# Split activations with 264 columns per K tile, and large buffers on multiples of 512 bytes

## The chip, the core and the metric

The kernel runs on one core of one Trainium2 chip, as one program. The metric is the device time of that core in microseconds, the median of three runs; a difference of 0.2% (5 us) is about what a measurement of this kernel can tell from none.

## What is computed

Two transformer-like blocks, one behind the other, on 256 tokens of width 2048, all in float32. Nearly all of the arithmetic is products of the activations with large weight matrices:

```python
# first block
h = rms(x) * (1 + scale1) + shift1;  z = h @ w_in                  # 2048 -> 4096
y = concat(s5_mixer(z_ssm), dilated_attention(q, k, v))
x = x + gate1 * (y @ w_out)                                         # 2048 -> 2048
h = rms(x) * (1 + scale2) + shift2
x = x + gate2 * ((silu(h @ w_ffn_gate) * (h @ w_ffn_up)) @ w_ffn_down)  # 2048 -> 5632 -> 2048
# second block, layer 0: attention over 256 tokens and 256 context tokens
z = modulate(x) @ w_in_attn;  z_ctx = modulate(ctx) @ w_in_attn
q, k, v from rms(c_q) @ wq_b, rms(c_kv) @ wkv_b, rope;  y = softmax(q k^T) v
x = layer_norm(alpha * x + gate * ((y * silu(g)) @ w_out_attn)) * g0 + b0
# layer 1: Fourier mixer
u, g = split(modulate(x) @ w_in_fourier)                            # 2048 -> 8192
x = layer_norm(alpha * x + gate * ((fft2(u).real * silu(g)) @ w_out_fourier)) * g1 + b1
```

The vectors shift, scale and gate come from silu(c) times further large matrices (w_ada, ada_w).

## The kernel before

Every weight matrix is read once from HBM, in units of two K tiles by 512 columns: `load` puts a unit (512 KB) into one of 8 slots of `raw`. ScalarE rounds it to the short float32r form (`high`, L191, into `whi`) and VectorE keeps what the rounding left off (`low`, L197, into `wlo`); both have 4 slots. The activations are split in the same way, into `hh` and `hl` (the normalised input of a product, 16 K tiles of 256 tokens each), `hidh` and `hidl` (the hidden activations of the feed-forward and the Fourier part), `ctxh` and `ctxl` (the context), `cqTh`, `cqTl`, `ckvTh`, `ckvTl` (the low-rank activations of the attention). A product is then three float32r matmuls: high by high, high by low, low by high.

TensorE works through the units in two forms. Each of its matmuls has its own weight load (LDWEIGHTS, the engine PEld in the profile), which reads the stationary operand, 128 columns or 512 bytes of every partition, while the matmul before it streams its moving operand.

- `multiply` (L208 to L210): tokens stay stationary (128 columns of `hh`, `hl`, `hidh`, ...), and 512 columns of `whi` or `wlo` move, which is 2048 bytes per partition. It serves the input projections, the output projections and the down projection of the hidden parts.
- `multiply_turned` (L220 to L222): 128 columns of `whi` or `wlo` stay, and the 256 tokens of one K tile of `hh` or `hl` move, 1024 bytes per partition. It serves the gate and up projections of the feed-forward, the input projection of the Fourier part and parts of the attention, so that its results come out with the hidden width on the partitions.

L2080 to L2082 are the turned form with `ctxh`, `ctxl` for one narrow stage. In a row of the profile the names behind the arrow are the moving operand, then the stationary one. Within a K tile, one stationary or moving tile follows the other with no wait; PE waits on semaphores only where a unit begins (`s_lo`).

The order of the work is written out by hand for each engine, with semaphores. The sync engine (SP) issues nearly all DMAs from one queue in program order; each load of `raw` waits until VectorE has used the slot (`s_lo`). `s_tp` counts the groups of transposes by which `xacc` (there it holds a normalised input) is turned into `hh`: 24 when the context is turned, 32 when the input of the attention is. After that, parts of `xacc` are free for other use.

Buffers are given out in the order of the `sb` calls, each behind the last; this is where the large ones begin in a partition, before the change (bytes, and the remainder by 512):

| buffer | begins at | by 512 |
|---|---|---|
| raw | 1152 | 128 |
| whi / wlo | 33920 / 50304 | 128 / 128 |
| hh / hl, each K tile 1024 bytes further | 91712 / 108096 | 64 / 64 |
| x / xacc | 124480 / 140864 | 64 / 64 |
| hidh / hidl | 175328 / 179424 | 224 / 224 |
| ctxh / ctxl | 191712 / 208096 | 224 / 224 |
| cqTh, cqTl, ckvTh, ckvTl | 197856 to 218336 | 224 |

## Time and profile before

| | |
|---|---|
| median of three runs | 2552.4 us (2551.64 to 2554.21) |
| the profiled execution, its own time | 2554.47 us |
| its span, first to last instruction | 2552.7 us |
| granted TensorE clock, mean of the span | 0.979 |
| PE busy / PEld busy | 2427.5 us (95%) / 2066.7 us (81%) |
| DVE, ACT, POOL busy | 1654.5, 1043.9, 221.0 us |
| chain that ended last, PE's share | 89% |
| DMA queue q1, share of 16 engines | 66.2%, 587.02 MB |

PE's busy time is a union of matmuls that overlap, so it says that the engine had work, not how fast it went. What a matmul costs in a stream is its pitch, the time from its start to the next one's start; it is read from the timeline as first start to last start, divided by the number of steps. A matmul row's own duration holds its way through the array as well, and is longer than its pitch.

### The profile page before, as it was taken

The page shows a single profiled execution, that of the slowest core. Times are in us where ns is not written, and L with a number is a line of the kernel's source. Part 1 is how long each engine was busy: PE and PEld are TensorE (multiplying, and loading weights), DVE is VectorE, ACT ScalarE, POOL GpSimd, SP SyncE. Part 2 cuts the span into 40 slices and gives each one's busy share as a digit, 9 for nine tenths or more (in the row PEclk, how much of TensorE's full clock was granted, in tenths as well). Part 3 has the DMA queues.
Part 4 walks back from the last instruction along what each step waited for, and adds up shares of the span by engine and source line. Part 5 has one row for each costly group of instructions (what it writes and reads, how often), then busy time and mean ns, then how long its engine had stood idle before and what let it go on. Part 6 is the DMA issues. An engine that isn't in the chain of part 4 may idle for free.

```text
span 2552.7 us, 37895 instructions
## 1 busy us (share of the span) xinstructions
PE 2427.5 (95%) x15430; PEld 2066.7 (81%) x15430; DVE 1654.5 (65%) x1869; ACT 1043.9 (41%) x1386; POOL 221.0 (9%) x200
## 2 busy tenths in 40 slices
PE   5899989989999999999999999999979999999995
PEld 1588765569888888998887888888768999999894
DVE  8655645457888888885776566555764575755557
ACT  2454764234333333333433454444433333333431
POOL 0139700010000000000011000000011000000000
PEclk9899999999999999999999999999989999999998
DMA  9845479958999999996553753333545585765551
GB/s 386 317 155 156 145 268 383 401 200 318 352 353 352 354 356 378 350 349 225 157 171 120 238 151 118 105 104 117 198 132 190 187 284 182 249 195 167 166 165 41
DMA packets 257583, 589.44 MB, mean 231 GB/s; under 512 B 20609, under 2 KB 29825, under 8 KB 256129
## 3 DMA queue, kind: packets, MB, share of 16 engines
q1 hardware_dynamic: 257408, 587.02, 66.2%
q8 instruction: 122, 2.00, 0.3%
q14 instruction: 53, 0.43, 0.0%
HBM read 584.85 MB, written 2.10 MB: 230 GB/s over the span
## 4 chain that ended last, share of the span: by engine, by line
PE 89%; DVE 4%; DMA 2%; ACT 2%; issue 1%; POOL 1%; SPq 0%; DVEq 0%; ACTq 0%
PE psum L208 13%; PE psum L210 12%; PE psum L220 12%; PE psum L209 12%; PE psum L221 12%; PE psum L222 12%; PE psum L292 3%; DMA start_slots<-in_w_ada 2%; PE psum L1881 1%; PE psum L2498 1%; DVE wlo L197 1%; PE psum L482 1%; PE psum L750 1%; PE psum L1895 1%; PE psum L877 1%
## 5 line engine op out<-in xcount | busy, mean ns | idle before, releaser
L197 DVE TENSOR_TENSOR wlo<-raw,whi 128x1024 fp32r<-128x1024 f32 (+2 forms) x728 | 881.2, 1225 | 570.5 <-ACT whi L191 565.6
L191 ACT CAST whi<-raw 128x1024 fp32r<-128x1024 f32 (+2 forms) x728 | 737.0, 1022 | 950.3 <-PE psum L222 496.3
L220 PE MATMUL psum<-hh,whi 128*128 128x256 f32 x2688 | 761.2, 283 | 5.0 <-DVE wlo L197 4.4
L221 PE MATMUL psum<-hh,wlo 128*128 128x256 f32 x2688 | 752.3, 280 | 0.0
L222 PE MATMUL psum<-hl,whi 128*128 128x256 f32 x2688 | 752.3, 280 | 0.0
L220 PEld LDWEIGHTS psum<-hh,whi 128*128 128x128 f32 x2688 | 509.2, 189 | 22.1 <-issue 11.2
L222 PEld LDWEIGHTS psum<-hl,whi 128*128 128x128 f32 x2688 | 511.1, 190 | 0.0
L221 PEld LDWEIGHTS psum<-hh,wlo 128*128 128x128 f32 x2688 | 507.1, 189 | 1.9 <-issue 1.0
L208 PE MATMUL psum<-whi,hh 128*128 128x512 f32 (+1 forms) x720 | 293.2, 407 | 9.9 <-DVE wlo L197 6.7
L210 PE MATMUL psum<-whi,hl 128*128 128x512 f32 (+1 forms) x720 | 281.9, 392 | 0.0
L209 PE MATMUL psum<-wlo,hh 128*128 128x512 f32 (+1 forms) x720 | 280.3, 389 | 0.0
L208 PE MATMUL psum<-whi,hidh 128*128 128x512 f32 x608 | 247.4, 407 | 12.7 <-DVE wlo L197 10.6
L210 PE MATMUL psum<-whi,hidl 128*128 128x512 f32 x608 | 242.9, 400 | 0.0
L209 PE MATMUL psum<-wlo,hidh 128*128 128x512 f32 x608 | 242.8, 399 | 0.0
L373 DVE SCALAR_TENSOR_TENSOR powers<-araw,cond,powers 128x1024 f32<-128x1024 f32 x150 | 192.3, 1282 | 8.4
L208 PEld LDWEIGHTS psum<-whi,hh 128*128 128x128 f32 x720 | 136.8, 190 | 61.0 <-issue 23.2
L210 PEld LDWEIGHTS psum<-whi,hl 128*128 128x128 f32 x720 | 136.4, 190 | 30.2
L209 PEld LDWEIGHTS psum<-wlo,hh 128*128 128x128 f32 x720 | 136.9, 190 | 28.2 <-issue 1.9
L208 PEld LDWEIGHTS psum<-whi,hidh 128*128 128x128 f32 x608 | 115.9, 191 | 51.0 <-issue 21.9
L470 POOL TENSOR_TENSOR rstd<-ms,mhalf 128x2 f32<-128x2 f32 x5 | 6.5, 1290 | 1601.5 <-DVE ms L455 707.6
L210 PEld LDWEIGHTS psum<-whi,hidl 128*128 128x128 f32 x608 | 115.6, 190 | 28.3
L209 PEld LDWEIGHTS psum<-wlo,hidh 128*128 128x128 f32 x608 | 116.0, 191 | 27.0 <-issue 0.7
(384 smaller groups left out, 2299.6 us busy)
## 6 DMA issues: line engine op xcount, KB each, us to landing
araw<-in_ada_w SPq DMA_DIRECT2D x128, 512.0 KB, 6.4
raw<-in_w_in_fourier SPq DMA_DIRECT2D x128, 512.0 KB, 3.9
raw<-in_w_ffn_gate SPq DMA_DIRECT2D x88, 512.0 KB, 9.1
raw<-in_w_ffn_up SPq DMA_DIRECT2D x88, 512.0 KB, 7.6
raw<-in_w_ffn_down SPq DMA_DIRECT2D x88, 512.0 KB, 9.9
raw<-in_w_in_attn SPq DMA_DIRECT2D x88, 512.0 KB, 4.4
araw<-in_w_ada SPq DMA_DIRECT2D x80, 512.0 KB, 7.6
start_slots<-in_w_ada SPq DMA_DIRECT2D x64, 512.0 KB, 8.2
```

The source lines that it names most:

```text
L191: nc.scalar.copy(whi[:, u % SPLITS, 0:kn, 0:w], raw[:, u % RING, 0:kn, 0:w]).then_inc(s_hi, 1)
L197: nc.vector.tensor_tensor(wlo[:, u % SPLITS, 0:kn, 0:w], raw[:, u % RING, 0:kn, 0:w], whi[:, u % SPLITS, 0:kn, 0:w].bitcast(F32), ALU.subt ...
L208: nc.tensor.matmul(o, ah[:, kt + k, a], h, start=(kt + k == first_kt), stop=False)
L209: nc.tensor.matmul(o, ah[:, kt + k, a], lw, start=False, stop=False)
L210: ins = nc.tensor.matmul(o, al[:, kt + k, a], h, start=False, stop=(kt + k == last_kt))
L220: nc.tensor.matmul(o, h, hh[:, kt + k], start=(kt + k == 0 and f % 2 == 0), stop=False)
L221: nc.tensor.matmul(o, lw, hh[:, kt + k], start=False, stop=False)
L222: ins = nc.tensor.matmul(o, h, hl[:, kt + k], start=False, stop=(kt + k == KT - 1 and f % 2 == 1))
L292: ins = nc.tensor.matmul(psum[32 * g:32 * g + 32, SET_BANKS[st][0]], condz[:, vectors - 1, kt, 3 - pi:35 - pi], slot(2 * r + e)[0][:, half ...
L373: ins = nc.vector.scalar_tensor_tensor(out=acc, in0=w, scalar=s, in1=acc, op0=ALU.mult, op1=ALU.add)
L482: ins = nc.tensor.transpose(psum[:, banks[r % 2], j * S + t * P:j * S + t * P + P], xn[:, t, kt * P:(kt + 1) * P], ident[:])
L750: ins = nc.tensor.matmul(psum[:, 4 + b, 32 * g:32 * g + 32], W[:, ri, 16 * b + g].rearrange("p i c -> p (i c)"), cpad[:, ri, 16 * b + g], ...
```

## The change

`hh` and `hl` get rows of 264 columns per K tile, of which 256 are used, so each K tile begins 1056 bytes behind the one before, and not 1024: by 512 the starts are 0, 32, 64, ..., 480 for the 16 K tiles. `fill` moves `raw` and everything behind it to a multiple of 512; `cond_windows` and `h32` move behind the small buffers, `pad` goes, `fill_2` is new, and `pool_scan_tmp` shrinks to make room. `wqk` (two rows of norm weights) no longer has a buffer of its own: it lies in a part of `xacc`, so its DMAs wait for `s_tp` at 32.

```diff
--- before.py
+++ after.py
@@ -109,6 +109,7 @@
         return stack.enter_context(nc.sbuf_tensor(name, shape, dt))
 
 
+    fill = sb(ctx, "fill", [P, 96])
     raw = sb(ctx, "raw", [P, RING, 2, CW])
     a1 = ExitStack()
     start_slots = sb(a1, "start_slots", [P, 8, 2 * CW])
@@ -116,14 +117,12 @@
     whi = sb(ctx, "whi", [P, SPLITS, 2, CW], F32R)
     wlo = sb(ctx, "wlo", [P, SPLITS, 2, CW], F32R)
     araw = sb(ctx, "araw", [P, 4, 2, CW])
-    condz = sb(ctx, "cond_windows", [P, 2, KT, 35])
-    pad = sb(ctx, "pad", [P, 16])
     powers = sb(ctx, "powers", [P, 2, CW])
     a1 = ExitStack()
     pre = sb(a1, "ssm_preparation", [P, 16 * CW])
     a1.close()
-    hh = sb(ctx, "hh", [P, KT, S], F32R)
-    hl = sb(ctx, "hl", [P, KT, S], F32R)
+    hh = sb(ctx, "hh", [P, KT, S + 8], F32R)[:, :, 0:S]
+    hl = sb(ctx, "hl", [P, KT, S + 8], F32R)[:, :, 0:S]
     x = sb(ctx, "x", [P, TT, D])
     xacc = sb(ctx, "xacc", [P, TT, D])
     ident = sb(ctx, "ident", [P, P])
@@ -142,7 +141,6 @@
 
     psum = ctx.enter_context(nc.psum_tensor("psum", [P, 8, CW], F32))
 
-    h32 = sb(ctx, "h32", [P, 2, 2, S])
     aim2 = sb(ctx, "aim2", [P, 2, 2, PAIRS])
     msq = sb(ctx, "msq", [P, TT, 16])
     rqk = sb(ctx, "rqk", [P, TT, 16])
@@ -153,13 +151,16 @@
     d4 = sb(ctx, "skip_columns", [P, PAIRS])
     sel = sb(ctx, "select", [P, 2, 32])
     onez = sb(ctx, "ones_window", [P, 64])
+    condz = sb(ctx, "cond_windows", [P, 2, KT, 35])
+    fill2 = sb(ctx, "fill_2", [P, 88])
+    h32 = sb(ctx, "h32", [P, 2, 2, S])
 
 
     m = ExitStack()
     proj = sb(m, "proj", [P, TT, 4096])
     kt4 = sb(m, "kt4", [P, PAIRS, P])
     bt_x = sb(m, "bt_x", [P, 16, P])
-    ptmp = sb(m, "pool_scan_tmp", [P, 900])
+    ptmp = sb(m, "pool_scan_tmp", [P, 784])
     m.close()
     row1 = proj[:, 1, 1024:3072]
 
@@ -2004,7 +2005,6 @@
     g3.close()
     ckvTh = sb(g2, "ckvTh", [P, 4, 512], F32R)
     ckvTl = sb(g2, "ckvTl", [P, 4, 512], F32R)
-    wqk = sb(g2, "wqk", [P, 2, HD])
     st6 = sb(g2, "st6", [P, 8, 6])
     mv6 = sb(g2, "mv6", [P, 6, 2])
     ms6 = sb(g2, "ms6", [P, 30])
@@ -2016,6 +2016,7 @@
     qp = xaf[:, 0:768].rearrange("p (t n) -> p t n", t=TT)
     kvp = xaf[:, 768:2816].rearrange("p (t n) -> p t n", t=4)
     kT2 = xaf[:, 2816:3328]
+    wqk = xaf[:, 3840:4096].rearrange("p (q e) -> p q e", q=2)
     qT2 = xaf[:, 3328:3840].rearrange("p (h s) -> p h s", h=2)
     prob2 = arawf[:, 0:1024].rearrange("p (t s) -> p t s", t=TT)
     pT2 = arawf[:, 1024:2048].rearrange("p (k s) -> p k s", k=4)
@@ -2867,6 +2868,7 @@
         sp.wait_ge(s_tp, 24)
         sp.dma_start(rope_a[:], dram["rope_a"].rearrange("(t p) n -> p t n", p=P)).then_inc(s_ropes, 16)
         sp.dma_start(rope_b[:], dram["rope_b"].rearrange("(t p) n -> p t n", p=P)).then_inc(s_ropes, 16)
+        sp.wait_ge(s_tp, 32)
         sp.dma_start(wqk[:, 0], dram["q_norm_b_2"][0].partition_broadcast(P)).then_inc(s_ropes, 16)
         sp.dma_start(wqk[:, 1], dram["k_norm_b_2"][0].partition_broadcast(P)).then_inc(s_ropes, 16)
         ain_sp(sp)
```

After it the large buffers begin here:

| buffer | begins at | by 512 |
|---|---|---|
| raw | 1536 | 0 |
| whi / wlo | 34304 / 50688 | 0 / 0 |
| hh / hl, each K tile 1056 bytes further | 87552 / 104448 | 0 / 0, then 32 more per K tile |
| x / xacc | 121344 / 137728 | 0 / 0 |
| hidh / hidl | 177024 / 181120 | 384 / 384 |
| ctxh / ctxl | 193408 / 209792 | 384 / 384 |
| cqTh, cqTl, ckvTh, ckvTl | 199552 to 220032 | 384 |

No matmul, vector operation or DMA is added or taken away, and none changes its place on its engine. On the SP queue, behind the loads of the context and ahead of those of the attention's input projection, stood before:

```order
L185 DMA raw<-in_w_in_attn 128x2x128 [waits unit_low] x8
L2868 DMA araw<-in_rope_a 128x2x128 [waits turned]
L2869 DMA cond_windows<-in_rope_b 128x2x256
L2870 DMA wqk<-in_q_norm_b 128x128
L2871 DMA wqk<-in_k_norm_b 128x128
L185 DMA raw<-in_w_in_attn 128x2x512 [waits unit_low] x8
L185 DMA raw<-in_w_in_attn 128x2x256 [waits unit_low]
```

and now:

```order
L186 DMA raw<-in_w_in_attn 128x2x128 [waits unit_low] x8
L2869 DMA araw<-in_rope_a 128x2x128 [waits turned]
L2870 DMA cond_windows<-in_rope_b 128x2x256
L2872 DMA xacc<-in_q_norm_b 128x128 [waits turned]
L2873 DMA xacc<-in_k_norm_b 128x128
L186 DMA raw<-in_w_in_attn 128x2x512 [waits unit_low] x8
L186 DMA raw<-in_w_in_attn 128x2x256 [waits unit_low]
```

The wait named `turned` is `s_tp`; the second one is new, and every later load of the queue stands behind it. The destination of the two norm rows is now named `xacc`. The other difference in the programs is that accesses to two K tiles of `hh` or `hl` at once have become two runs of 256 columns, where they were one of 512.

## Rows read from the trace of the kernel before

**Rows 1.** The page: busy times, and the chain that ended last.

```profile
PE 2427.5 (95%) x15430; PEld 2066.7 (81%) x15430; DVE 1654.5 (65%) x1869; ACT 1043.9 (41%) x1386; POOL 221.0 (9%) x200
...
PE 89%; DVE 4%; DMA 2%; ACT 2%; issue 1%; POOL 1%; SPq 0%; DVEq 0%; ACTq 0%
```

**Rows 2.** Windows: stretch, its us, PE busy, granted clock, DMA share, GB/s.

```profile
0.00:100.00 100.00, 64.96 (x448) 0.96 1.00 394
900.00:1100.00 200.00, 200.00 (x1432) 1.00 0.96 355
2100.00:2300.00 200.00, 200.00 (x1425) 1.00 0.63 205
```

**Rows 3.** Timeline of PE: start us, duration; turned form, first and last of 21.

```profile
599.83 0.28 PE L220 MATMUL psum<-hh,whi 128*128 128x256 f32 x1
...
602.10 0.28 PE L222 MATMUL psum<-hl,whi 128*128 128x256 f32 x1
```

**Rows 4.** Timeline of PE, turned form later, first and last of 21.

```profile
1199.73 0.28 PE L222 MATMUL psum<-hl,whi 128*128 128x256 f32 x1
...
1202.09 0.28 PE L221 MATMUL psum<-hh,wlo 128*128 128x256 f32 x1
```

**Rows 5.** Line L220: the two stretches, then the run; count, min/median/max ns.

```profile
L220 PE MATMUL psum<-hh,whi x7: 276/276/276, 599.8 to 601.9; 128*128 128x256 f32 x7
L220 PE MATMUL psum<-hh,whi x7: 281/281/281, 1199.9 to 1202.0; 128*128 128x256 f32 x7
L220 PE MATMUL psum<-hh,whi x2688: 276/281/683, 557.0 to 2469.6; 128*128 128x256 f32 x192
```

**Rows 6.** Timeline of PE, multiply with hh stationary, first and last of 19.

```profile
1859.80 0.39 PE L210 MATMUL psum<-whi,hl 128*128 128x512 f32 x1
...
1863.92 0.39 PE L210 MATMUL psum<-whi,hl 128*128 128x512 f32 x1
```

**Rows 7.** Timeline of PE, multiply with hidh stationary, first and last of 21.

```profile
1334.68 0.40 PE L208 MATMUL psum<-whi,hidh 128*128 128x512 f32 x1
...
1339.37 0.39 PE L210 MATMUL psum<-whi,hidl 128*128 128x512 f32 x1
```

**Rows 8.** Line L210, by stationary buffer: count, min/median/max ns.

```profile
L210 PE MATMUL psum<-whi,hl x720: 307/392/628, 110.6 to 1874.9; 128*128 128x512 f32 x172, 128*128 128x320 f32 x8
L210 PE MATMUL psum<-whi,hidl x608: 391/397/632, 650.0 to 2531.1; 128*128 128x512 f32 x152
L210 PE MATMUL psum<-whi,ctxl x64: 392/398/632, 1348.5 to 1403.1; 128*128 128x512 f32 x64
L210 PE MATMUL psum<-whi,ckvTl x64: 392/396/400, 1553.1 to 1753.4; 128*128 128x512 f32 x64
```

**Rows 9.** Timeline of PE, turned form with ctxh moving, first and last of 9.

```profile
1409.92 0.28 PE L2080 MATMUL psum<-ctxh,whi 128*128 128x256 f32 x1
...
1410.88 0.28 PE L2082 MATMUL psum<-ctxl,whi 128*128 128x256 f32 x1
```

**Rows 10.** Timeline of PE: full float32 matmuls of 256 and of 64 columns.

```profile
1582.12 1.89 PE L2498 MATMUL psum<-araw,xacc 128*128 128x256 f32 x8
...
199.84 2.06 PE L815 MATMUL psum<-proj,bt_x 128*128 128x64 f32 x17
```

**Rows 11.** Timeline of the SP queue where the wait moves.

```profile
1397.79 0.47 SPq L2870 DMA_DIRECT2D wqk<-in_q_norm_b  x1
1398.30 0.43 SPq L2871 DMA_DIRECT2D wqk<-in_k_norm_b  x1
1398.81 0.40 SPq L185 DMA_DIRECT2D raw<-in_w_in_attn  x1
```

**Rows 12.** Timeline of PE, last transposes that raise the turned count.

```profile
1403.33 0.60 PE L482 MATMUL psum<-ident,xacc 128*128 128x128 f32 x4
```

**Rows 13.** Loads of raw from 1398 to 1412.5 us, time to landing.

```profile
DMA to landing us min/median/max: 3.5/5.4/7.4
```

**Rows 14.** Timeline: the cast of the first unit behind the wait, and its matmul.

```profile
1409.09 2.95 ACT L191 CAST whi<-raw 128x1024 fp32r<-128x1024 f32 x3 [0.31 <-PE psum L2082]
...
1411.54 0.47 PE L208 MATMUL psum<-whi,hh 128*128 128x512 f32 x1 [0.38 <-DVE wlo L197]
```

## Prediction, made before the result

> **What bounds the kernel.** I read the page first, then the windows, then the timeline of TensorE at single matmuls. On the page PE has work for 2427.5 of 2552.7 us, and 89% of the chain that ended last is PE's [rows 1]; between 900 and 1100 us, and again between 2100 and 2300 us, it is busy in all of the 200 us at a granted clock of 1.00, which is the 2.4 GHz level [rows 2]. So the time is, nearly everywhere, a number of matmuls times the pitch from one start to the next, and the reader is to look for pitches that differ where the shape does not.
>
> In the turned form (256 columns) the 20 steps from 599.83 to 602.10 us give 2.27/20 = 113.5 ns [rows 3], and the 20 from 1199.73 to 1202.09 give 118.0 ns [rows 4]: the same line, shape, buffers and clock, at two levels. The two go with durations of 276 and 281 ns, and the median over the run is 281, so more than half of the matmuls stand at the slow level [rows 5]; I put it at 60%, a mean pitch of 0.4 x 113.5 + 0.6 x 118.0 = 116.2 ns. In `multiply` (512 columns) the pitch is 4.12/18 = 228.9 ns with hh and hl stationary [rows 6] and 4.69/20 = 234.5 ns with hidh and hidl [rows 7]. The moving operand is whi or wlo both times; what differs is that hh lies 64 bytes and hidh 96 bytes from whi, by 512. The medians for the context and the low-rank buffers, which lie like hidh, are 396 to 398 ns against 392 for hl [rows 8]. So where the stationary operand lies goes with 5.6 ns a matmul, and the place of buffers can matter.
>
> How much is to be had? 256 columns at 2.4 GHz are 106.7 ns and 512 are 213.3 ns. A full float32 matmul of 256 columns shows (1.89 - 0.38)/7 = 216 ns a record, with no loss beyond 3 ns over 512 array cycles [rows 10]. The 64-column one still takes (2.06 - 0.275)/16 = 112 ns, so a weight load with its matmul does not come faster than that there. These are my floors: 216 ns and 112 ns.
>
> **The change, part by part.** Nothing is added or removed; four things can cost or give.
>
> Stationary operands of the hidden parts, context and low-rank key part. From hidh, ctxh and ckvTh on line 208 there are 608 + 64 + 64 matmuls, on three lines, each as often, 2208 [rows 8]. Their distance from whi goes from 96 bytes to 384, a multiple of 128. The nearest row is hh's, whose distance is a multiple of 64: I take its 228.9 ns. 2208 x 5.6 ns = -12 us. Ends: -2208 x 18.5 = -41 us at the floor of 216 ns, and +12 us if the new distance costs once more what the old one does.
>
> The turned form. 3 x 2688 = 8064 matmuls [rows 5]. The moving operand now begins 32 bytes further for every K tile, that is, after every 12 matmuls, while whi and wlo begin at multiples of 512. A slow level that holds through hundreds of equal matmuls needs the two streams to stand alike each time; with the start moving, I expect it to hold for a smaller share: 1 ns less in the mean, 115.2 ns, -8 us. Ends: all at the fast level, -2.7 x 8064 = -22 us, or at the floor of 112, -34 us; upward, the pitch that stands in the row with ctxh moving, 0.96/8 = 120 ns [rows 9], +3.8 x 8064 = +31 us.
>
> `multiply` with hh stationary. 720 less the 32 narrow ones, times three: 2064 [rows 8]. The K tiles take all sixteen distances in turn. I take no change, with the ends -12.9 x 2064 = -27 us (floor) and +5.6 x 2064 = +12 us (all like hidh).
>
> The moved wait. The SP queue issued the norm rows at 1397.79 and 1398.30 us and the first load of the attention's input projection at 1398.81 [rows 11]. Now the rows wait for the last group of transposes, which starts at 1403.33 and lasts 0.60 us [rows 12]; with about 1 us for the two DMAs the first load goes out near 1405.0, and every later load of the queue stands behind it. A load there lands after 3.5 to 7.4 us, median 5.4 [rows 13], so near 1410.4; ScalarE wanted it at 1409.09, and PE's first matmul on it starts at 1411.54, after a wait on VectorE [rows 14]. That delay of about 1 us passes to PE: +1 us, ends 0 and +4. It happens once. The ring of 8 slots is then refilled while PE works on the first units.
>
> The two-run accesses. The casts and subtractions that write hh and hl in runs of 256 columns: taken at 0, since ACT is busy 41% and DVE 65% [rows 1] and PE hides them; if each cost 0.1 us more on the forty or so casts (eight for each of five normalised inputs) and the turned tiles stood on the path, +4 us.
>
> Sum: -12 - 8 + 0 + 1 + 0 = -19 us. The profiled execution takes 2554.47 us (span 2552.7), 2.1 us above the median of the three runs, 2552.4; -19 on the former is 2535.5, on the median 2533.
>
> A rule of the Trainium skill speaks against all but the wait. "TensorE: Matmul & The Clock Gate", in "Part 2: What happens when you issue a matmul", says that PE has two independent SBUF read ports, one for the streaming operand and one for LDWEIGHTS, so that loading the next weights takes no read bandwidth from the running matmul. By it the distance of the two buffers could not matter. The trace agrees in that loads and matmuls overlap, and not in that the pitch is 228.9 ns with one stationary buffer and 234.5 with another.
>
> **Rivals.**
>
> *The layout changes nothing.* The loss over the floor belongs to float32r streaming, and the levels come from chance in how a stretch begins. For it: 113.5 and 118.0 ns at one and the same layout [rows 3, 4]. Against it: 228.9 and 234.5 ns. Only the wait is left: +1, 2553 us. The port rule of the same page and section would give this one. Chance 0.13.
>
> *Every second K tile meets the worse relation.* If what makes hidh slow is that it begins 32 bytes off a multiple of 64 from whi, the padding gives this to every odd K tile of hh and hl, and only takes it away from the hidden parts. The turned form would have half its matmuls at the 120 ns of ctxh, which is off in the same way, and half at 116.2: +1.9 x 8064 = +15 us; `multiply` with hh +2.8 x 2064 = +6; hidden parts -12; wait +1. Sum +10 us, 2563 us, and 2574 if the hidden parts gain nothing. It decides from a mean turned pitch of about 116.7 ns upward, where the loss of the turned form and of hh eats the 12 us. For it: both buffers that are off by 32 are the slow ones [rows 7, 9]. Against it: two places are few, and the 120 ns were read in a short stretch between waits. Chance 0.30.
>
> *The rotation breaks the coupling.* The turned form all at 113.5 ns, -22 us, and all 512-column matmuls half way to the floor, at 222.4: -12.1 x 2208 = -27 and -6.5 x 2064 = -13 us; wait +1. Sum -61 us, 2491 us. Against it: the feed-forward stretch already has the DMA engines at a share of 0.96 and 355 GB/s, where the start of the kernel reaches 394 GB/s at 1.00 [rows 2], so a stretch there can get some 4 to 10% faster and not more, and the fast level has been seen with constant distances only. For it: no distance in the trace reaches the floor, and all of them are constant. Chance 0.20.
>
> **How the numbers follow.** The forecast, 2533 us with its own range 2518 to 2547, has 0.37. Faster by over 0.2% (5 us, about what a measurement of this kernel can tell) collects the forecast and the third rival, less a small part of the forecast's upper side: 0.55. The second rival and a part of the first's spread give 0.31 slower, and 0.14 stays for within 0.2%. For the range, the low end takes in the third rival and some of what is beyond it, 2480, and the high end the second with its worse form, 2574; the full bounds of the sum, about -100 and +60 us, would need every term at its end at once.
>
> **What would show it.** The timeline of the turned form: mean pitch below 116 over a stretch, and no stretch of hundreds of matmuls at 118. The medians of L210: hidl, ctxl and ckvTl at or below 392 ns. A pattern with 12 slow and 12 fast matmuls by turns would be the second rival. At about 1404 us the queue shows the norm rows, and PE's first L208 row behind the context waits about 1 us longer. The forecast is wrong if the median durations of L220 rise above 281, if those of hidl do not fall, or if a stretch of the feed-forward ends up waiting for loads of raw.

## The result, and the profile after

The changed kernel takes 2571.87 us (median of four runs, 2569.68 to 2575.47), the kernel before, beside it on the same chip, 2553.31 us (2551.64 to 2554.52). The ratio is 1.0075, with an interval of 1.0059 to 1.0091: slower by 19 us. The forecast was 2533 us, so its sign was wrong, by 39 us. The time lies outside the forecast's own range (2518 to 2547 us) and inside the wide one (2480 to 2574 us), near the upper end that the second rival had set.

The page of the changed kernel, busy times and the shares of the chain that ended last, to be read against [rows 1]:

```profile
PE 2443.1 (95%) x15430; PEld 2081.0 (81%) x15430; DVE 1652.6 (64%) x1869; ACT 1043.9 (41%) x1386; POOL 219.4 (9%) x200
...
PE 90%; DVE 4%; DMA 2%; ACT 1%; issue 1%; POOL 1%; SPq 0%; DVEq 0%; ACTq 0%
```

PE has the same 15430 matmuls and 15.6 us more busy time. DVE and ACT have no more than before, so the accesses in two runs of 256 columns cost nothing that can be seen. The span of the profiled executions grows by 15.2 us, from 2552.7 to 2567.9; the medians of all runs differ by 18.6. So the question is again one of pitch and not of waits.

The page's groups of instructions (count, busy us, mean ns of one, idle before and what ended it):

```profile
L221 PE MATMUL psum<-hh,whi 128*128 128x256 f32 x2688 | 767.5, 286 | 4.9 <-DVE wlo L198 4.4
```

The durations by line and buffer (count, then min/median/max ns), for [rows 5] and [rows 8]; the line numbers of the matmuls are one higher than before:

```profile
L221 PE MATMUL psum<-hh,whi x2688: 276/281/683, 556.5 to 2485.4; 128*128 128x256 f32 x192
...
L211 PE MATMUL psum<-whi,hl x720: 307/394/629, 108.1 to 1887.7; 128*128 128x512 f32 x172, 128*128 128x320 f32 x8
...
L211 PE MATMUL psum<-whi,hidl x608: 388/393/632, 653.8 to 2546.4; 128*128 128x512 f32 x152
...
L211 PE MATMUL psum<-whi,ctxl x64: 388/393/632, 1356.7 to 1411.1; 128*128 128x512 f32 x64
...
L211 PE MATMUL psum<-whi,ckvTl x64: 389/393/405, 1564.3 to 1764.9; 128*128 128x512 f32 x64
```

The stationary buffers of the hidden part fell as hoped, from 397 to 393 ns; `hl` rose from 392 to 394. For the turned line the median says nothing, 281 before and after: the median of a mixture of 276 and 281 does not move while the shares do. The pitch does. The timeline of PE in the changed kernel, start us and duration, two rows of the turned form with 18 steps between them:

```profile
1202.27 0.28 PE L222 MATMUL psum<-hh,wlo 128*128 128x256 f32 x1
...
1204.40 0.28 PE L222 MATMUL psum<-hh,wlo 128*128 128x256 f32 x1
```

2.13/18 = 118.3 ns, like the slow stretch of [rows 4]; but now there is no fast stretch to set against it. Single steps near 600 us, where before stood at 113.5 ns [rows 3], read 119, 121, 120, 120, 115, 117, 122, 120 ns. Over the whole run I took the mean of the step from each matmul's start to the next one's, without the longer steps in which a unit begins or something is waited for (above 131 ns at 256 columns, above 248 ns at 512):

| pitch, ns | matmuls | before | after | makes, us |
|---|---|---|---|---|
| turned form | 8064 | 116.13 | 118.25 | +17.1 |
| `multiply`, hh and hl stationary | 2064 | 229.3 | 232.6 | +6.8 |
| `multiply`, hidden, context, ckvT stationary | 2208 | 234.1 | 232.7 | -3.1 |
| `multiply`, cqT stationary, 384 columns | 144 | 173.6 | 175.9 | +0.3 |

That is +21 us. With the longer steps counted in, the sums of all steps are +17.6 us for the turned form, +5.0 for hh and hl stationary, -6.0 for hidden, context and ckvT stationary, +1.3 at the end of the context stage (the moved wait, below), and -2.7 for everything else: +15.2, the growth of the span. So the longer steps and the rest of the kernel take back some 6 us. That is not PE's slowness handed back by its waits: PE waited 22.3 us on VectorE's `wlo` in `multiply` before and 23.7 us after, longer by no more than the moved wait, while the wait for the first loads of `start_slots` fell from 33.8 to 31.9 us and was 35.2 us in the padding-only run below, so it varies by as much from one execution to the next.

The windows of the changed kernel (stretch, its us, busy time of PE, PEld, DVE, ACT and POOL, then clock, DMA share, GB/s) show no change of the clock, and no PE that waits for transfers, beside [rows 2]:

```profile
900.00:1100.00 200.00, 200.00 (x1443) 177.94 (x1442) 164.92 (x142) 76.07 (x76) 0.00 (x0) 1.00 0.96 361
2100.00:2300.00 200.00, 200.00 (x1381) 185.80 (x1381) 121.35 (x111) 75.05 (x81) 0.00 (x0) 1.00 0.66 214
```

The granted clock is 1.00, the level of 2.4 GHz, as before. The second stretch has 1381 matmuls in the 200 us where it had 1425: the stretches do not hold quite the same work, but PE is busy throughout in both.

And the moved wait, as the timeline shows it, on the SP queue and on PE (start us, duration, and in brackets the idle time ahead):

```profile
1405.40 0.47 SPq L2870 DMA_DIRECT2D cond_windows<-in_rope_b  x1
...
1412.01 0.34 SPq L2872 DMA_DIRECT2D xacc<-in_q_norm_b  x1
1412.39 0.43 SPq L2873 DMA_DIRECT2D xacc<-in_k_norm_b  x1
1412.87 8.34 SPq L186 DMA_DIRECT2D raw<-in_w_in_attn  x9
```

```profile
1411.38 0.60 PE L483 MATMUL psum<-ident,xacc 128*128 128x128 f32 x4
...
1420.96 0.47 PE L209 MATMUL psum<-whi,hh 128*128 128x512 f32 x1 [1.73 <-DVE wlo L198]
```

The norm rows leave 0.03 us after the last group of transposes has ended, the loads behind them; PE's wait grows from 0.38 us [rows 14] to 1.73. That is +1.3 us, once.

### The profile page after: what moved, and what is told of

It reads as the page before. It is cut to its first block, busy times and chain, and to the rows that moved or that the text cites. A ratio compares the mean times of both kernels' runs of the same rounds, so it can differ in the third digit from the quotient of the medians.

```text
span 2567.9 us, 37895 instructions
## 1 busy us (share of the span) xinstructions
PE 2443.1 (95%) x15430; PEld 2081.0 (81%) x15430; DVE 1652.6 (64%) x1869; ACT 1043.9 (41%) x1386; POOL 219.4 (9%) x200
## 4 chain that ended last, share of the span: by engine, by line
PE 90%; DVE 4%; DMA 2%; ACT 1%; issue 1%; POOL 1%; SPq 0%; DVEq 0%; ACTq 0%
PE psum L209 13%; PE psum L221 13%; PE psum L211 13%; PE psum L210 13%; PE psum L222 12%; PE psum L223 12%; PE psum L293 3%; DMA start_slots<-in_w_ada 2%; PE psum L1882 1%; PE psum L2499 1%; DVE wlo L198 1%; PE psum L483 1%; PE psum L751 1%; PE psum L1896 1%; PE psum L1899 1%
## 5 line engine op out<-in xcount | busy, mean ns | idle before, releaser
L210 PE MATMUL psum<-wlo,hh 128*128 128x512 f32 (+1 forms) x720 | 282.8, 393 | 0.0
L210 PE MATMUL psum<-wlo,hidh 128*128 128x512 f32 x608 | 240.8, 396 | 0.0
L209 PEld LDWEIGHTS psum<-whi,hh 128*128 128x128 f32 x720 | 136.7, 190 | 64.6 <-issue 24.6
L210 PEld LDWEIGHTS psum<-wlo,hh 128*128 128x128 f32 x720 | 136.8, 190 | 29.8 <-issue 1.9
L210 PEld LDWEIGHTS psum<-wlo,hidh 128*128 128x128 f32 x608 | 115.0, 189 | 26.1 <-issue 0.7
```

Source lines behind the costliest of these rows:

```text
L209: nc.tensor.matmul(o, ah[:, kt + k, a], h, start=(kt + k == first_kt), stop=False)
L210: nc.tensor.matmul(o, ah[:, kt + k, a], lw, start=False, stop=False)
```

## What the experiments showed

In what follows the *distance* is where an activation tile begins less where the tile of `whi` begins, by 256 bytes (the runs below show why by 256). All tiles of one constant-stride buffer have one distance. Before: hh and hl 192, hidden and context 96. After: hh and hl pass through 0, 32, ..., 224 twice in the 16 K tiles, hidden and context 128.

Sorted by that distance, the turned matmuls of the changed kernel have these mean pitches, and K tiles 256 bytes apart agree to 0.2 ns:

| distance | 0 | 32 | 64 | 96 | 128 | 160 | 192 | 224 |
|---|---|---|---|---|---|---|---|---|
| first 8 K tiles | 119.0 | 118.2 | 118.1 | 118.9 | 118.7 | 117.4 | 117.4 | 118.3 |
| last 8 K tiles | 119.1 | 118.3 | 118.1 | 118.9 | 118.6 | 117.5 | 117.2 | 118.3 |

### The distance by itself

A kernel of its own, with the reference's work left out, holds 16 activation buffers at the 16 places by 32 bytes and runs the two forms on each, equal buffers of weights, the same order of high and low parts:

```python
a = acts[n]                     # buffers acta, actb, ... each 32 bytes further from w
if form == 0:                   # turned: 256 columns of the activations move
    nc.tensor.matmul(psum[:, b, 0:256], w[:, int(hl), wk, 128 * f:128 * f + 128], a[:, int(m == 2)], ...)
else:                           # multiply: 512 columns of the weights move
    nc.tensor.matmul(psum[:, b], a[:, int(m == 2), 128 * t:128 * t + 128], w[:, int(hl), wk], ...)
```

> A kernel for itself that leaves all of the reference's work out. It runs float32r matmuls in groups of 24 in the turned form (256 columns moving, the weights stationary) and of 12 in the form of multiply (512 columns of weights moving), eight groups for each of sixteen activation buffers acta to actp, which lie 0, 32, ..., 480 bytes by 512 from the weights. Ahead of each group stands one short full float32 matmul of a different width, so that each group begins at another moment. Theory A1: the mean pitch and the durations depend on the distance and repeat after 256 bytes (acta as acti, actb as actj, and so on), lowest near 192 and 448 (actg, acto) for the turned form, where they reach 276 ns of duration (113.3 ns of pitch), highest near 0 and 256; range over the distances about 3 ns. Rival A2/A3: no dependence on the distance beyond 0.5 ns, all sixteen at the same mix of levels.

Its span is 808.4 us. The durations of the turned form at some of the places, by moving buffer (count, min/median/max ns, first and last start; acta is at 0, actc 64, actd 96, acte 128, actg 192, acti 256, acto 448):

```profile
L75 PE MATMUL psum<-acta,w x192: 277/283/367, 22.2 to 46.8; 128*128 128x256 f32 x192
...
L75 PE MATMUL psum<-actc,w x192: 276/276/365, 71.3 to 94.8; 128*128 128x256 f32 x192
...
L75 PE MATMUL psum<-actd,w x192: 277/282/367, 95.1 to 119.6; 128*128 128x256 f32 x192
...
L75 PE MATMUL psum<-acte,w x192: 274/281/367, 119.9 to 144.2; 128*128 128x256 f32 x192
...
L75 PE MATMUL psum<-actg,w x192: 276/276/366, 168.9 to 192.4; 128*128 128x256 f32 x192
...
L75 PE MATMUL psum<-acti,w x192: 277/283/365, 217.1 to 241.6; 128*128 128x256 f32 x192
...
L75 PE MATMUL psum<-acto,w x192: 276/276/366, 363.8 to 387.2; 128*128 128x256 f32 x192
```

The same 192 matmuls take 24.6 us from first to last start at 0, 23.5 at 64, 24.5 at 96, 24.3 at 128, 23.5 at 192; acti repeats acta and acto repeats actg. With the group beginnings left out the pitches are:

| distance | 0 | 32 | 64 | 96 | 128 | 160 | 192 | 224 |
|---|---|---|---|---|---|---|---|---|
| 256 columns, ns | 119.8 | 117.1 | 114.5 | 119.7 | 118.6 | 118.2 | 114.0 | 118.2 |
| 512 columns, ns | 230.9 | 232.7 | 233.3 | 234.2 | 232.6 | 233.4 | 230.3 | 233.1 |

The places from 256 to 480 give the same to 0.1 ns (230.9 and 230.7 at 0 and 256 with 512 columns), so the period is 256 bytes. Here the case is nearly settled: 192, the place of hh before, is the best of the eight in both forms, 96 (hidden before) is the worst for 512 columns, and 128 (hidden now) is 1.6 ns better and no more. No place is below 114 ns or 230 ns in this map. The range is 6 ns in the turned form, twice what was expected, and the second good place, 64, was not foreseen.

The map is not exact to its last digit. The eight groups of one buffer begin at different moments, and at 64 two of them have 117.8 ns and six 113.3: the turned form has two levels there, and 114.5 is their mixture. So one placement can read otherwise in another kernel.

The same map in steps of 16 bytes, to see whether 32 was too coarse (reference's work left out, here and in the next):

```diff
-DISTS = [0, 32, 64, 96, 128, 160, 192, 224, 256, 288, 320, 352, 384, 416, 448, 480]
+DISTS = [0, 16, 32, 48, 64, 80, 96, 112, 128, 144, 160, 176, 192, 208, 224, 240]
```

> The distance map again, with the reference's work left out: sixteen activation buffers acta to actp at 0, 16, 32, ..., 240 bytes from the weights. If the fastest places lie at multiples of 64 (113.5 to 114.5 ns at 64 and 192 in the first map), the odd steps of 16 should be no faster than the even ones, 117 to 120 ns. Rival: a finer step finds a place below 113.3 ns, or one that is at 113.3 in all groups, which would be a better layout than 192.

The turned pitches from 0 to 240 are 119.7, 116.4, 117.1, 118.4, 113.9, 119.7, 119.7, 115.1, 118.7, 118.5, 118.3, 119.2, 113.8, 118.8, 118.1, 117.1 ns. The minima stay at 64 and 192. The expectation of 117 to 120 ns for the odd steps missed at 16 (116.4) and at 112 (115.1), which are faster than both of their neighbours among the multiples of 32. At 512 columns 240 is the lowest, 228.6 ns, and 176 reads 229.9, both below every place of the first map, so for that form a finer step did find better places.

In the kernel three distances matter, not one: high activation, low activation and low weights, each against the high weights. The 64 combinations of 0, 64, 128, 192:

```diff
+# by 256: (low weights - high weights, high activations - high weights, low - high activations)
+DISTS = [(a, b, c) for a in (0, 64, 128, 192) for b in (0, 64, 128, 192) for c in (0, 64, 128, 192)]
```

> A kernel for itself that leaves the reference's work out, with high and low parts placed apart: low weights 0, 64, 128 or 192 bytes by 256 from the high weights, high activations 0 to 192 from the high weights, low activations 0 to 192 from the high ones, 64 cases, four groups each. If only the distance between what one matmul moves and what is loaded beside it counts, the mean of a case is the mean over its three pairs, and the best case has all three at 64 or 192: nothing below 113.3 ns in the turned form and 228 ns at 512 columns. Rival: some case gets under that, towards 112 and 216 ns, because high and low then never meet.

Turned: (128, 192, 0) 113.8 ns and (128, 64, 0) 113.9 are the best, (0, 64, 0) has 114.4, (0, 192, 0) 115.8, and (0, 0, 0) is the worst of all with 119.8. At 512 columns (128, 128, 0) has 228.6 ns, (0, 0, 0) 229.5, (128, 192, 0) 230.5, the worst, (192, 64, 128), 234.3. Low weights that lie 128 from the high ones give a good place in each form, but not the same one: at 512 columns (128, 0, 0) has 233.7 ns. That combination is tried in the whole kernel below.

The theory of pairs failed in half of its best cases. Eight of the 64 have all three distances (high activations from high and from low weights, low activations from high weights) at 64 or 192. The four with high and low activations at the same place have 113.8 to 115.8 ns, the four with them 128 apart 117.8 or 117.9. So the high and the low activations have to lie alike as well, and one distance does not say everything. The four groups of (0, 192, 0), which is the kernel before, have 117.6, 117.8, 113.8 and 114.0 ns: both levels again, 115.8 in the mean, where the first map had 114.0 at the same place. At 512 columns the two kernels differ by up to 1.4 ns at one placement (0: 230.9 and 229.5).

The whole effect spans 6 ns in both forms, and no placement of these reaches the floors of 112 and 216 ns that the prediction had set.

### Which part of the change costs

The padding alone, on the kernel before, with every other buffer where it was or moved by a multiple of 512:

```diff
-    hh = sb(ctx, "hh", [P, KT, S], F32R)
-    hl = sb(ctx, "hl", [P, KT, S], F32R)
+    hh = sb(ctx, "hh", [P, KT, S + 8], F32R)[:, :, 0:S]
+    hl = sb(ctx, "hl", [P, KT, S + 8], F32R)[:, :, 0:S]
```

> The kernel before with one edit: hh and hl get 264 columns per K tile. Every other large buffer keeps its remainder by 512 (raw, whi, wlo 128; hidh, hidl, ctxh, ctxl 224); wqk stays where it was, so no wait moves. Theory A (the rotation of hh and hl is what costs): in the profile of the changed kernel the turned pitch rose from 116.1 to 118.3 ns in the mean (8064 matmuls, 17 us) and that of multiply with hh from 229.3 to 232.6 ns (2064, 7 us), while the hidden parts gained 1.3 ns (2208, 3 us). So this kernel should be 24 us slower than before (2577 us), slower than the changed kernel by the 3 us, with hidh still at 234.1 ns. Rival B (the common 512-byte starts cost, and the rotation not): within 5 us of before, turned pitch at 116. Rival C (the moved wait costs most of it): within 5 us of before.

2577.02 us (2575.65 to 2577.88), ratio 1.0093 [1.0079, 1.0107]. Its durations, turned line and hidden part:

```profile
L222 PE MATMUL psum<-hl,whi x2688: 276/281/415, 562.7 to 2494.2; 128*128 128x256 f32 x192
```

```profile
L210 PE MATMUL psum<-whi,hidl x608: 391/397/628, 658.6 to 2554.5; 128*128 128x512 f32 x152
```

The hidden parts stay at 397 ns (pitch 234.1), the turned form goes to 118.2 and hh stationary to 232.6, both as in the changed kernel. +2.0 x 8064 = +16 and +3.3 x 2064 = +7 make +23, and the median rises by 24.6. So the padding alone costs at least as much as the whole change. The rest of the change gives back 6 us by the medians (24.6 less 18.6), of which the hidden parts explain 3; the two intervals overlap, so the other 3 are not shown.

The opposite: the change with its moves, its wait and its multiples of 512, but without the padding:

```diff
-    hh = sb(ctx, "hh", [P, KT, S + 8], F32R)[:, :, 0:S]
-    hl = sb(ctx, "hl", [P, KT, S + 8], F32R)[:, :, 0:S]
+    hh = sb(ctx, "hh", [P, KT, S], F32R)
+    hl = sb(ctx, "hl", [P, KT, S], F32R)
```

> The changed kernel with one edit: hh and hl with 256 columns per K tile again. whi, wlo, hh and hl all begin on multiples of 512, hidh and the context at 384; the moved wait stays. In the changed kernel the K tiles that lie at 0 or 256 by 512 from whi had the highest mean pitch of all sixteen, 119.0 ns, against 117.3 ns for those at 192 and 448. Theory A1 (the distance by 256 decides, whether it changes or not): the turned form stays at about 119 ns in the mean, +2.9 ns on 8064 = +23 us against before, multiply with hh at about 231.5, +4 us, hidden parts -3 us: about 2577 us. Rival A2 (that the distance changes at all is what costs, a constant one does not): turned at 116 ns or below, about 2550 us.

2576.39 us (2571.71 to 2584.4), ratio 1.0093 [1.0077, 1.0109]. Its durations:

```profile
L223 PE MATMUL psum<-hl,whi x2688: 278/283/415, 563.2 to 2500.8; 128*128 128x256 f32 x192
...
L211 PE MATMUL psum<-whi,hidl x608: 388/393/632, 660.3 to 2561.1; 128*128 128x512 f32 x152
```

Now the median of the turned line moves too, to 283 ns, as at acta: distance 0 in every K tile. The pitch is 119.9 ns, +3.8 x 8064 = +30 us, and hh stationary gains 1.3 ns (228.0, -3 us), hidden 1.6 (-4 us): +24 in sum, as the medians have it. The 2577 us that were expected came in part by luck, since the turned form was 0.9 ns slower than expected and hh stationary 3.5 ns faster. So there is no merit in large buffers on multiples of 512, on their own or in common; and given that hh begins at distance 0, the padding may even help: 2576.39 against 2571.87 us, though the two intervals, 1.0077 to 1.0109 and 1.0059 to 1.0091, overlap, so that is not shown. The change came from a good place, and both halves of it leave that place.

The moved wait alone, on the kernel before:

```diff
-    wqk = sb(g2, "wqk", [P, 2, HD])
+    wqk = xaf[:, 3840:4096].rearrange("p (q e) -> p q e", q=2)
...
+        sp.wait_ge(s_tp, 32)
         sp.dma_start(wqk[:, 0], dram["q_norm_b_2"][0].partition_broadcast(P)).then_inc(s_ropes, 16)
```

> The kernel before with one edit: wqk lies in xacc, and its two DMAs wait for s_tp at 32, as in the changed kernel; every buffer that a matmul reads stays where it was. The forecast's term for this is +1 us (0 to +4): 2553 to 2554 us, the same within what is measured. Rival C (the moved wait carries a part of the 19 us): 2560 us or more, with a gap of several us on PE near 1411 us.

2554.17 us against 2554.05, ratio 1.0005 [0.9996, 1.0014], over eleven runs: no change that can be measured. On the timeline it is there nevertheless:

```profile
1402.60 0.34 SPq L2871 DMA_DIRECT2D xacc<-in_q_norm_b  x1
...
1403.46 4.86 SPq L185 DMA_DIRECT2D raw<-in_w_in_attn  x7
...
1411.50 0.47 PE L208 MATMUL psum<-whi,hh 128*128 128x512 f32 x1 [1.69 <-DVE wlo L197]
```

1.69 us of idle where [rows 14] has 0.38, so +1.3 us, too little to tell beside the interval of 0.1% on each side.

### Moving starts, or the places they pass through

The padding does two things at once: the start moves from K tile to K tile, and it visits bad places. A second stand-alone kernel (reference's work again left out) parts them. Its three buffers of 16 K tiles all begin at distance 192; the rows are 1024, 1056 and 1280 bytes, so the first stands still, the second moves as in the change, and the third moves by 256 bytes each time, which by 256 is standing still:

```diff
+DISTS = [1024, 1056, 1280]
+        skip((192 - at[0]) % 512)
+        acts.append(sb("act" + "abc"[n], [P, 16, d // 4], F32R)[:, :, 0:256])
```

> A kernel for itself that leaves the reference's work out: runs over 16 K tiles, 12 matmuls each in the turned form and 6 with 512 columns, 24 runs for each of three K tile strides, all beginning 192 bytes from the weights: 1024 bytes (acta, a constant distance), 1056 (actb, the change's stride, every 32nd byte in turn), 1280 (actc, the place moves by 256 for each K tile). Theory A1 (the distance by 256 decides): acta and actc alike at about 114 ns turned and 230 ns at 512 columns, actb at the mean over the places or above, 117.5 to 118.3 and 232.5. Rival A2 (that the place moves is what costs): actc as slow as actb.

Durations by buffer (acta 1024, actb 1056, actc 1280), with first and last start:

```profile
L77 PE MATMUL psum<-acta,w x4608: 276/276/531, 24.6 to 552.5; 128*128 128x256 f32 x192
...
L77 PE MATMUL psum<-actb,w x4608: 276/281/363, 552.7 to 1102.7; 128*128 128x256 f32 x192
...
L77 PE MATMUL psum<-actc,w x4608: 276/276/366, 1103.0 to 1631.5; 128*128 128x256 f32 x192
...
L82 PE MATMUL psum<-w,acta x2304: 388/392/482, 1631.8 to 2165.8; 128*128 128x512 f32 x192
...
L82 PE MATMUL psum<-w,actb x2304: 387/394/481, 2166.1 to 2706.9; 128*128 128x512 f32 x192
...
L82 PE MATMUL psum<-w,actc x2304: 388/392/482, 2707.3 to 3240.7; 128*128 128x512 f32 x192
```

The same 4608 matmuls take 527.9, 550.0 and 528.5 us; the pitches are 113.4, 118.3 and 113.6 ns, and at 512 columns 229.5, 232.6 and 229.3. Moving costs nothing, and the places cost all of it. 118.3 and 232.6 are also, to the tenth, the two pitches of the changed kernel. A plain mean over the eight places of the map would be 117.5 ns, though. The missing 0.8 is in the table by K tile above: distances 64 and 192 read 118.1 and 117.3 there, and not 114.5 and 114.0, while 0 and 96 are only 0.8 below theirs. Within the padded rows, 12 matmuls at a good place (one K tile of a unit) between others at bad places stay near the slow level.

### Which types care

The same at eight places with full float32 operands (256 columns) and with bfloat16 ones (256 and 512), reference's work left out:

```diff
+DISTS = [0, 32, 64, 96, 128, 160, 192, 224]
-    w = sb("w", [P, 2, 2, 512], F32R)
+    w = sb("w", [P, 2, 2, 512])
+    wb = sb("wb", [P, 2, 2, 512], BF)
+            a, ww = (acts[n], w) if form == 0 else (bacts[n], wb)
```

> The distance map with the reference's work left out, for other types than float32r: full float32 (acta to acth) with 256 columns moving, and bfloat16 (bacta to bacth) with 256 and 512 columns moving, at 0, 32, ..., 224 bytes from the weights. In the kernel before, full float32 matmuls stand at 216 ns a record in every place, with buffers at remainders of 64, 128 and 224 by 512. If the coupling needs an operand of four bytes at one column a cycle, both types should show no dependence on the distance: float32 216 ns at all eight, and bfloat16 one value at all eight. Rival: bfloat16 depends on the distance too, and the lesson carries over to bfloat16 kernels.

Durations of bfloat16 at place 0 (the other seven have the same pitch), the weight load last:

```profile
L84 PE MATMUL psum<-bacta,wb x192: 269/273/280, 707.9 to 729.8; 128*128 128x256 bf16 x192
...
L89 PE MATMUL psum<-wb,bacta x96: 376/379/387, 885.5 to 907.0; 128*128 128x512 bf16 x96
...
L84 PEld LDWEIGHTS psum<-bacta,wb x192: 95/98/181, 707.8 to 729.7; 128*128 128x128 bf16 x192
```

Groups of full float32 at the places 192 and 0 (busy us and mean ns):

```profile
L84 PE MATMUL psum<-actg,w 128*128 128x256 f32 x384 | 84.7, 380 | 0.0
...
L84 PE MATMUL psum<-acta,w 128*128 128x256 f32 x384 | 84.7, 380 | 0.0
```

Neither depends on the place, with the low weights at 0: float32 215.8 ns a record within the groups at 256 columns (512 were not run), bfloat16 109.2 ns at 256 columns and 215.85 at 512, at all eight. So float32r pays 5 to 11 ns above bfloat16's pitch for the same columns at 256, and 13 to 18 at 512, by the place. Its weight load is recorded at 188 ns where bfloat16's takes 98, longer than the turned pitch itself, so beside a turned float32r matmul a load is always under way (PEld is busy in 470.00 of 470.00 us between 30 and 500 us of the kernel with the three strides). In what the two would meet, if they do, no run shows.

### Does the whole kernel follow the map

Hidden parts moved alone, by 96 bytes, so that they stand at 192; hh, whi and the wait as before:

```diff
+    shift = sb(ctx, "shift", [P, 24])
     m = ExitStack()
```

> The kernel before with one edit: 24 unused columns ahead of the hidden and context buffers, so that hidh, hidl, ctxh, ctxl, ckvTh and cqTh begin at 320 by 512 (64 by 256), as hh does by 256, and not at 224. Nothing else moves against whi. Theory A1 (the distance from whi by 256 decides, here 192 for both): the 2208 matmuls of 512 columns with these as the stationary operand fall from 234.1 to about 229.3 ns, -11 us, and the time to about 2542 us. Rival A3 (only the full 512 counts, or the distance is not what decides): no change within 5 us, 2553 us.

2533.43 us (2529.44 to 2535.68), ratio 0.9926 [0.9912, 0.9939]: 9 us better than expected. Durations, turned line and hidden part:

```profile
L223 PE MATMUL psum<-hl,whi x2688: 276/276/419, 555.3 to 2445.0; 128*128 128x256 f32 x192
```

```profile
L211 PE MATMUL psum<-whi,hidl x608: 388/394/628, 648.3 to 2506.0; 128*128 128x512 f32 x152
```

The hidden, context and ckvT parts fell to 229.8 ns, 4.4 x 2208 = 10 us. But the turned form fell as well, from 116.1 to 114.35 ns, 14 us, though nothing about its own operands changed; its median is now 276 ns. Together that is 24 of the 25.0 us by which the profiled span falls; the medians differ by 19, as the profiled execution is the fastest of its five.

What changed is seen in single stretches. The run has 40 stretches of 90 to 430 turned steps without a longer one. In the kernel before, 15 of them have 113.4 to 113.7 ns and 25 have 117.8, and none lies between. The kernel with the moved wait alone, which has the same layout, repeats this for each of the 40, with a mean of 116.14 ns, so the level of a stretch is no chance. With the hidden parts at 192 only 9 stretches are slow. In the feed-forward, pieces of the down projection (hidden stationary) and of the turned form alternate, so I read it as a state that is handed on: a stretch keeps the level at which it begins. The first map says the same with no other engine at work: its groups at 64 differ only in the short matmul ahead of them, and so in the moment at which they begin, and have 113.3 or 117.8 ns. The next run tests whether that holds for another place.

```diff
-    shift = sb(ctx, "shift", [P, 24])
+    shift = sb(ctx, "shift", [P, 40])
```

> The kernel before with one edit: 40 unused columns ahead of the hidden and context buffers, so that they begin 0 bytes from whi by 256, where e4_hidden_at_64 has 192 and before has 96. In the distance map, 512 columns moving take 230.9 ns at 0, 230.3 at 192 and 234.2 at 96. So the hidden parts should come down to about 231 ns, 3 ns x 2208 = -7 us. What the run is for is the turned form, whose distance is the same (192) in before, e4 and here, and whose mean pitch was 116.1 in before and 114.3 ns in e4. Theory P (a level is a phase that a stretch takes over from the matmuls ahead of it, and hidden parts at a distance that itself repeats cleanly hand over the fast one): the turned form changes again, to some value other than 116.1. Rival Q (114.3 in e4 came from hidden and hh standing at the same distance): the turned form stays at 116.1 here or gets slower. Time by P about 2535 to 2546 us, by Q about 2546 us.

2532.62 us (2527.96 to 2543.65), ratio 0.9922 [0.9905, 0.9939]. Durations, turned line and hidden part:

```profile
L223 PE MATMUL psum<-hl,whi x2688: 276/276/416, 555.3 to 2448.9; 128*128 128x256 f32 x192
```

```profile
L211 PE MATMUL psum<-whi,hidl x608: 387/389/632, 647.8 to 2508.7; 128*128 128x512 f32 x152
```

Hidden at distance 0 has 227.5 ns, -6.6 x 2208 = -15 us, where 231 were expected, and the turned form 115.5 ns, 0.6 x 8064 = 5 us less: its pitch changed again with the place of another buffer. Again 25 of the 40 stretches are slow, but others and shorter ones, 3047 steps where the kernel before has 4107. So the two levels of the turned form [rows 3, 4] are not chance; which one a stretch has shifts with what comes between. What is handed on inside PE is not visible in any row.

Last, the best combination of the 64 for the turned form, in the whole kernel: wlo 128 from whi, hh and hl at 192 as before, hidden parts at 128:

```diff
     whi = sb(ctx, "whi", [P, SPLITS, 2, CW], F32R)
+    apart = sb(ctx, "apart", [P, 32])
     wlo = sb(ctx, "wlo", [P, SPLITS, 2, CW], F32R)
...
-    pad = sb(ctx, "pad", [P, 16])
+    pad = sb(ctx, "pad", [P, 48])
...
+    shift = sb(ctx, "shift", [P, 8])
     m = ExitStack()
```

> The kernel before with wlo moved 128 bytes away from whi by 256, hh and hl left at 192 from whi, and the hidden and context buffers at 128 from whi. In the map with the parts apart, the turned form had 113.8 ns at (low weights 128, activations 192), against 115.8 with the low weights at 0; 512 columns moving had 228.6 ns at (128, 128), the lowest of 64. The kernel before has 116.1 ns on 8064 turned matmuls and 234.1 on the 2208 of the hidden parts: -2.2 x 8064 = -18 us and -5.5 x 2208 = -12 us, so about 2523 us, 10 us below e4 and e5, if the map holds inside the kernel. Rival (what matmuls hand over to each other weighs as much as their own distance): somewhere between 2523 and 2540 us, not clearly below e4.

2524.41 us (2521.95 to 2528.91), ratio 0.9885 [0.9869, 0.9902]: the fastest of all the kernels here, 31 us below the kernel before and 47 below the changed one. Its interval lies below those of the last two runs. Durations, then two rows of the timeline with 36 steps between them:

```profile
L224 PE MATMUL psum<-hl,whi x2688: 276/276/419, 556.4 to 2439.5; 128*128 128x256 f32 x192
```

```profile
L212 PE MATMUL psum<-whi,hidl x608: 388/391/632, 649.5 to 2500.1; 128*128 128x512 f32 x152
```

```profile
1185.02 0.28 PE L224 MATMUL psum<-hl,whi 128*128 128x256 f32 x1
...
1189.10 0.28 PE L224 MATMUL psum<-hl,whi 128*128 128x256 f32 x1
```

4.08/36 = 113.3 ns in the very stretch that stood at 118.0 [rows 4]; it begins at 1192.5 us in the kernel before and at 1182.2 us here. None of the 40 stretches is slow now, all have 113.4 to 113.8 ns, and in the changed kernel all 40 had 117.9 to 118.4. Over the run the turned form has 113.7 ns (-2.45 x 8064 = -20 us), hidden 229.0 (-5.1 x 2208 = -11), hh 230.6 (+1.3 x 2064 = +3): -28, against -30.6 measured. The run moves the low weights and the hidden parts together; in the whole kernel the two were not tried apart.

## Why the prediction was wrong, point by point

- **What bounds the kernel** held: PE's pitch at full clock, and no wait. That the place of a buffer matters held too, and more strongly than said.
- **The turned form** is the step that failed, and it decides the sign. It had -8 us and measured +17. The reasoning was that the slow level needs two streams that stand alike each time, and that a moving start would break it. The two levels and the share of 60% at the slow one were right (4107 of 6388 steps in the long stretches are slow), but the runs show the reverse of the step: the fast level is what a constant distance of 192 allows, one of two good places out of eight, and a moving start passes through the six others (rows of 1024 and 1056 bytes by themselves: 113.4 and 118.3 ns). It took the fast level from all of the 15 long stretches that had it. The rows had not told which of the two levels was the ordinary one, and I took the slow one to be the accident. The sign that was to show this, a median of L220 above 281 ns, did not come either: the median stayed and the mean rose. The upper bound, the 120 ns of ctxh moving [rows 9], was the honest measure: it is distance 96, 119.7 ns in the map.
- **Hidden parts, context, low-rank key** were mis-sized: -12 us expected, -3.1 measured. The nearest row was taken to be hh's, as a "multiple of 64". But hh stands at 192 (64 bytes short of a multiple of 256, where 64 bytes beyond was read), and the new place is 128, 232.6 ns in the map and 232.7 in the kernel. Where the period is 256, the multiples of 64 are four different places. A move to 192 or 0 gave 10 and 15 us.
- **`multiply` with hh stationary**: 0 taken, +6.8 measured, inside its ends of -27 and +12, of which the upper (all like hidh) was the nearer one: seven of the eight places are slower than 192 in the first map. In the whole kernel 0 is not one of them, as hh stationary had 228.0 ns there against 229.3 at 192.
- **The moved wait**: +1 expected with ends 0 and +4, 1.3 measured, on the path that was worked out: norm rows behind the last transposes, loads behind them, PE's first matmul on VectorE.
- **The two-run accesses**: 0, as expected. DVE 1654.5 and 1652.6 us, ACT 1043.9 both times.
- **The steps that are not stream** had no term: they and the rest of the kernel take back some 6 us of the +21. What makes them shorter stays open. In the run with the low weights apart, where PE is faster, they do not grow either: the sums of all steps fall by 30.8 us, and the pitches account for 28 of them.

Of the rivals, the second had the right sign and nearly the right size, +10 or, with nothing for the hidden parts, +21, against +19. The measured 118.25 ns lies above its threshold of 116.7 ns, but no run of the padded rows lies near enough to test that figure. Its reason was wrong. It held that being 32 bytes off a multiple of 64 is what is slow, and so that every second K tile loses; the map has 0 as slow as 96 (119.8 and 119.7 ns), 64 fast and 128 slow, and in the changed kernel the pitch does not alternate from K tile to K tile (119.0, 118.2, 118.1, 118.9). So its nearness to the time is luck. "The layout changes nothing" falls with the padding-only run, where 24.6 us come from layout alone; "the rotation breaks the coupling" falls with the strides.

The rule that was weighed ("TensorE: Matmul & The Clock Gate", Part 2, in the Trainium skill: separate read ports for streaming and for LDWEIGHTS, so that neither takes bandwidth from the other) agrees with the runs in bfloat16 and full float32, which have one pitch at all eight places. With float32r the conclusion that the prediction drew from it, that the distance cannot matter, does not hold: 113.8 to 119.8 ns by placement alone, and there the measurement decides. Whether the two reads are what meets is not shown.

Three things stay open. That the period is 256 bytes, and that 64 and 192 are the good places at 256 columns, while at 512 columns it is 0 and 192 (228.6 ns at 240 in the finer map), is read off maps and not explained. That the turned form takes over a state from its neighbours is inferred, from stretches that keep one of two levels and from two runs in which the share of slow ones moved with another buffer. And a kernel with rows of 1280 bytes in hh and hl was tried only by itself, not in the whole kernel.

## What to carry to other kernels

Where a kernel is bound by float32r matmuls back to back, try the placement of the buffers, with these as the first candidates. At 256 moving columns: activations 64 or 192 bytes from the weights by 256, high and low ones alike, and the low part of the weights 128 bytes from the high one. At 512 columns: activations at 128 where the low weights lie 128 apart (228.6 ns; 0 would be among the worst there, 233.7), and at 0 where they lie at the same place (227.5 to 230.9). Here that was 31 us of 2555 for three small fillers. Rows padded so that the start wanders trade a good place for worse than the mean of all. Read the effect from the pitch of starts, since the median duration of a mixture stood at 281 ns while 17 us went by. With bfloat16 or full float32 none of the eight places tried was better than another.

## What the runs showed of the hardware that was not expected

- The pitch of a float32r matmul depends on the distance between moving and stationary operand with a period of 256 bytes: 113.8 to 119.8 ns at 256 columns and 228.6 to 234.3 at 512 in the maps, at one and the same granted clock of 1.00.
- Full float32 (215.8 ns a record at 256 columns) and bfloat16 (109.2 and 215.85 ns) do not depend on it, at the eight places tried.
- At a good place the turned form has two levels, and a stretch keeps one of them: of the 40 long stretches of the kernel before 15 have 113.4 to 113.7 ns and 25 have 117.8, the same ones in a second kernel of the same layout. With the low weights 128 bytes from the high ones, at (128, 192, 0), all 40 have 113.4 to 113.8.
- The pitch of one form changes with the place of another form's operands: the turned form had 116.1, 115.5 and 114.35 ns with its own operands untouched and the hidden parts at 96, 0 and 192. That it is handed on from the form that runs ahead is inferred.
- A good place within a row of changing ones is lost: 117.3 ns at 192 within the padded rows, 113.4 where the distance stays at 192 (rows of 1024 bytes by themselves).
